# A decoder step on one core: the ninth and tenth weight buffers stay in turn until piece 80, and a fourth quad is written out

## What was changed

- `WIDE` goes from 40 to 80: pieces 40 to 79 take ten slots in turn as well, pieces from 80 on eight. The wait at L612 goes with it: piece n waits for n - 10 until piece 87, then for n - 8.
- `FIRST_QUADS` goes from 3 to 4: pieces 72 to 95 are written out for SP and PE, with single transfers of 2 MB, and the loop starts with the fifth quad, piece 96.
- Piece 16 comes in two transfers of 1 MB, both issued after the same wait for seven pieces used.
- The semaphore values follow: `halves_landed` has the slots 0, 1, 2, 3, 4 and 6, and `landed` counts on from `ODD`, the loads of a slot in the written quads.

```diff
-        WIDE = 4 * (NSLOT + 2)
-        FIRST_QUADS = 3
+        WIDE = 8 * (NSLOT + 2)
+        FIRST_QUADS = 4
...
         def halves_landed(j, n):
 
-            return 16 if n >= SPLIT and j <= 4 else 0
+            return 16 if n >= SPLIT and j in (0, 1, 2, 3, 4, 6) else 0
 
         def landed(q, n):
 
 
-            return 48 * q + 16 * (n // NSLOT) + halves_landed(n % NSLOT, SPLIT)
+            return 48 * q + (16 * (ODD + n // NSLOT + 1 - 3 * FIRST_QUADS) + halves_landed(n % NSLOT, SPLIT))
...
             fetch_columns(SPLIT + 4, 1, piece_slot(4)[:, 2 * D:4 * D])
-            for n in range(SPLIT + 5, FIRST_QUADS * PIECES * UNROLL):
+            sp.wait_ge(sem("piece_used"), 6)
+            fetch(SPLIT + 5)
+            for h in range(2):
+                sp.wait_ge(sem("piece_used"), 7)
+                fetch_columns(SPLIT + 6, h, piece_slot(6)[:, 2 * h * D:2 * (h + 1) * D])
+            for n in range(SPLIT + 7, FIRST_QUADS * PIECES * UNROLL):
 
                 sp.wait_ge(sem("piece_used"), n - (NSLOT if n >= WIDE + NSLOT else NSLOT + 2) + 1)
                 fetch(n)
```

## The program it belongs to

```python
for e in range(N_EXPERTS):                      # 32
    gu = ht @ w_gu[e] + b_gu[e]                 # (tokens, 1024) @ (1024, 2048)
    x_glu = jnp.minimum(gu[:, :D_EXPERT], SWIGLU_LIMIT)
    x_lin = jnp.clip(gu[:, D_EXPERT:], -SWIGLU_LIMIT, SWIGLU_LIMIT)
    act = x_glu * jax.nn.sigmoid(SWIGLU_ALPHA * x_glu) * (x_lin + 1.0)
    out = out + dense_gate[:, e:e + 1] * (act @ w_dn[e] + b_dn[e])
```

## Where the time went without the edit

| | us |
|---|---|
| median of 3 runs (1254.75 to 1255.7) | 1255.46 |
| the profiled execution | 1255.2 |
| its span, first to last instruction | 1253.5 |
| PE busy | 1230.0 |
| DVE busy | 432.5 |
| ACT busy | 220.1 |
| POOL busy | 31.7 |

### Its profile

How to read it: one execution, slowest core, us unless ns; L and a number is a source line. 1 busy time by engine, 2 the same in 40 slices (tenths; PEclk the granted TensorE clock), 3 DMA queues, 4 the chain that set the end, 5 groups by cost and what they waited for, 6 DMA issues and landing times.

```text
span 1253.5 us, 18197 instructions
## 1 busy us (share of the span) xinstructions
PE 1230.0 (98%) x7181; PEld 583.0 (47%) x7181; DVE 432.5 (35%) x1269; ACT 220.1 (18%) x457; POOL 31.7 (3%) x81
## 2 busy tenths in 40 slices
PE   9999999999999999999999999999999999999997
PEld 7888747866633333333334333333333333333332
DVE  5859792452322332222223322222222222222222
ACT  2441434221311111111111111111111111111112
POOL 4001100100000000000000000000000000000000
PEclk9999999999999999999999999999999999999999
DMA  9533468699999999999999999999999999999994
GB/s 312 175 101 122 160 217 323 221 421 390 401 400 426 424 429 426 419 428 427 428 433 430 432 433 428 431 429 435 435 430 431 428 435 435 431 425 428 427 425 185
DMA packets 49909, 470.52 MB, mean 375 GB/s; under 512 B 6460, under 2 KB 6845, under 8 KB 27181
## 3 DMA queue, kind: packets, MB, share of 16 engines
q1 hardware_dynamic: 45502, 458.71, 87.8%
q0 software_dynamic: 2560, 9.80, 2.3%
q10 hardware_dynamic: 1791, 1.19, 0.4%
HBM read 463.97 MB, written 6.29 MB: 375 GB/s over the span
## 4 chain that ended last, share of the span: by engine, by line
PE 84%; DMA 15%; DVE 0%; ACT 0%; issue 0%; SPq 0%; POOL 0%; DVEq 0%; POOLq 0%
PE banks L1298 47%; DMA ring<-in_w_gu 14%; PE banks L777 14%; PE banks L1393 5%; PE banks L1108 4%; PE banks L1376 2%; PE banks L1353 2%; PE banks L1365 1%; DMA region_m<-in_cache_mem_v 1%; PE banks L1190 1%; PE banks L842 1%; PE banks L875 0%; PE banks L1211 0%; PE banks L1510 0%; PE banks L950 0%; PE banks L1178 0%
## 5 line engine op out<-in xcount | busy, mean ns | idle before, releaser
L1298 PE MATMUL banks<-ring,region_p 128*64 128x512 f32 x2200 | 486.9, 595 | 9.5 <-DMA ring<-in_w_gu 9.1
L1298 PEld LDWEIGHTS banks<-ring,region_p 128*64 128x64 f32 x2200 | 152.8, 137 | 325.3 <-issue 307.4
L2514 DVE TENSOR_SCALAR region_p<-banks 128x512 f32<-128x512 f32 x31 | 21.4, 692 | 630.4 <-PE banks L1298 630.4
L1298 PE MATMUL banks<-region_m,region_p 128*64 128x512 f32 x736 | 164.2, 595 | 3.6 <-DMA region_m<-in_w_gu 3.6
L777 PE MATMUL banks<-hT,ring 128*128 128x264 f32 (+1 forms) x512 | 118.2, 387 | 0.0
L777 PEld LDWEIGHTS banks<-hT,ring 128*128 128x128 f32 x512 | 95.5, 190 | 16.2 <-ACT region_m L1703 0.8
L1298 PEld LDWEIGHTS banks<-region_m,region_p 128*64 128x64 f32 x736 | 51.1, 137 | 109.2 <-issue 101.4
L2480 DVE TENSOR_TENSOR xT<-xT,banks 128x264 f32<-128x264 f32 x248 | 89.5, 422 | 0.7
L1393 PE MATMUL banks<-region_p 64*128 64x264 f32 x496 | 82.1, 415 | 0.0
L1892 ACT COPY region_p<-banks 128x264 f32<-128x264 f32 x33 | 12.5, 379 | 345.8 <-PE banks L1365 345.8
L1393 PEld LDWEIGHTS banks<-region_p 64*128 64x128 f32 x496 | 52.0, 185 | 34.8 <-issue 30.4
(11 more groups left out here) (439 smaller groups left out, 883.8 us busy)
## 6 DMA issues: line engine op xcount, KB each, us to landing
ring<-in_w_gu SPq DMA_DIRECT2D x24, 4096.0 KB, 27.2
ring<-in_w_gu SPq DMA_DIRECT2D x40, 2048.0 KB, 16.1
ring<-in_w_dn SPq DMA_DIRECT2D x12, 4096.0 KB, 29.8
ring<-in_w_dn SPq DMA_DIRECT2D x20, 2048.0 KB, 17.0
region_m<-in_w_gu SPq DMA_DIRECT2D x8, 4096.0 KB, 27.2
region_m<-in_w_gu SPq DMA_DIRECT2D x14, 2048.0 KB, 18.2
region_m<-in_w_dn SPq DMA_DIRECT2D x8, 2048.0 KB, 19.8
region_m<-in_w_dn SPq DMA_DIRECT2D x4, 4096.0 KB, 29.8
```

What stands on the lines that cost most here:

```text
L1298: ins = pe.matmul(bank[n][u * SLOTS:(u + 1) * SLOTS, :], lhs, rhs, start=start, stop=stop)
L2514: dve.tensor_scalar(xg, bank[0][:, :], 7.0, None, ALU.min).then_inc(sem("glu_clipped"), 1)
```

## Timing with the edit

New time over old: 1.0021, so close to no change.

The changed kernel takes 1258.41 us (median of 10 runs, 1256.17 to 1259.97) against 1255.58 us before (10 runs, 1254.13 to 1260.38): ratio 1.0021, interval [1.0011, 1.0030], so between 1.4 and 3.8 us slower. The profiled execution after has a span of 1256.8 us and a time of 1258.53.

What follows compares the result with a forecast made beforehand. The prediction took the full weight stream, ending in piece 187's landing, as the bound; 0 for buffers, 1.6 for transfers and 1.3 for code gave +2.9 us, 1258.1 profiled and 1258.3 as median, range 1256.2 to 1260.0.

Steps and rivals of the forecast that it cites:

- The end is the landing of piece 187 plus 38.6: Last expert's second piece: PE waits for its landing at 1214.9; 38.6 us of untouched work follow to the span's end.
- Deeper buffers give 0: Pieces 48 to 87 issued up to two pieces earlier: the stream never ran dry, so the gain is 0.
- Transfers +1.6: Pieces 72 to 95 as singles instead of pairs, nine pieces newly in halves: +1.6 us, bounds 1.4 and 1.9.
- Code +1.3: PE's fourth quad written out brings five more 16 KB code fetches, which delay the weight stream by 1.3 to 1.4 us.
- Its place: Last quad: 24th to 26th code fetch near 1148, 1173, 1197; two late landings, near 1180 and 1203.
- The fetches hidden (1): Code fetches cost the weight stream nothing more, only transfers count: +1.6 us, time 1257.1; chance 0.24.
- The deep queue absorbs lateness (2): Between 500 and 760 the deeper queue makes fetch delays of 2.7 us vanish: -1.1 us, time 1254.4; chance 0.07.
- Every fetch dear (3): Each of five fetches in the loop's first pass costs 1.0: +7 to 8 us, time 1263; chance 0.05.
- The cut does not matter (4): The number of transfers has no price, only code counts: +1.3 us, time 1256.8; chance 0.09.

Runs made afterwards that it cites:

- narrow4: The changed kernel with WIDE back at 40, so only pieces up to 39 use ten slots; ratio to the kernel before 1.0021 [1.0012, 1.0030].
- quads2: The kernel before with two quads written out, the loop of pairs starting at piece 48; ratio to the kernel before 1.0021 [1.0012, 1.0030].
- split: The kernel before with each 4 MB pair of the loop issued as two 2 MB transfers; ratio to the kernel before 1.0038 [1.0025, 1.0052].
- code4: The kernel before with the fourth quad written out in PE's program only, SP's transfers unchanged; ratio to the kernel before 1.0009 [1.0000, 1.0018].
- before_again: Second execution of the unchanged kernel before, for one profile; 822.20 us from 40 MB landed to piece 187, against 822.28 in the first.
- code5: The kernel before with two more quads written out in PE's program only, SP's transfers unchanged; ratio to the kernel before 1.0014 [1.0005, 1.0023].

## Looking back

### Why the prediction was right

Forecast 1258.3, measured 1258.41; slower by 0.21%, forecast 0.23%. The terms were right; that the two times meet within 0.1 us is luck. The ten runs after spread over 3.8 us, the interval is 1.4 to 3.8 us, and of the 3.3 us between the two profiles 0.5 came from ahead of 40 MB, for which the sum had no term. On the measured way the change costs 2.95 and 2.77 us, against a forecast of 2.9. Point by point:

1. **The end is the landing of piece 187 plus 38.6.** Right: 1218.36, PE starts at 1218.38, 38.4 to the end. In both kernels PE starts on it within 0.1 us of its landing.
2. **Deeper buffers give 0.** Right: no gap was there to close (piece 48 lands 4.96 behind piece 47 after the change, as two halves), and narrow4 loses nothing by leaving them out. What dryness costs is shown by quads2: 2.9 us. "No gap" holds for the last share only: at piece 48 the leading shares of the kernel before did run out of work (above), which the landings don't show, and which changed no sum here.
3. **Transfers +1.6.** Right: 21 more at 0.072 are 1.5, and split confirms the price with 48 of them. Written as 0.04 for a single and 0.08 for two halves it was rounded a little high. The SP issues added are these 21 too, not 24.
4. **Code +1.3.** Right in size: +1.52 and +1.33 in lateness between the pairs of executions, and +1.31 in code4, where nothing else was changed. The five new fetches of the loop's first pass cost 0.17, forecast 0.15.
5. **Its place.** Half right. The 24th to 26th fetch came at 1153.7, 1178.9 and 1197.4 (forecast 1148, 1173, 1197), but they showed as one landing 1.44 late at 1203.6 and not as two of 1.0 and 0.4. I had taken a pattern of one execution, "one fetch in eight costs 1.0 and the one behind it 0.4", for a rule; the rule is the sum of a round, and the fetches that seemed to cost nothing were hidden behind a share that was later still.
6. **Rivals.** The fetches hidden (1): out by code4. The deep queue absorbs lateness (2): the changed kernel has 1.85 and 1.62 before piece 72, the kernel before 1.62 and 1.60; nothing was absorbed. Every fetch dear (3): out, five of them cost 0.17. The cut does not matter (4): out by split.

The Trainium skill (Runtime: NRT & Kernel Launch, Instruction fetch mechanics) calls the refills of PE's instruction memory mostly hidden, and says that kernels prefer full unrolling. For PE they are hidden here: it never waited for one. For a kernel that is bound by its weight stream they are not: a round of eight costs that stream about 1.5 us, and the loop, for which no fetch comes from 905 to 1107 us in the kernel after, is the cheaper form.

### What to carry to other kernels

When a queue of transfers is never empty, more buffers can't make it faster; look for the one landing that the end hangs on, and count what the edit puts into the stream before it: transfers, and code. Written-out code was paid for in the same stream here, in steps, and the passes of the loop that needed no fetch were not. A transfer lands with the last of its sixteen shares, so a small extra transfer on one engine shows only if that engine is already the last; look at the spread of the rises, not at the landings alone. Before joining transfers or moving a loop's start, compare each issue with the landing ahead of it: an issue that came 0.4 us after that landing cost 2.9 us.

### What the runs showed that I had not expected

- A transfer of 144 packets costs the full stream 0.072 us beside its bytes (2.41 us per MB), the same for 2 and 4 MB and within 0.01 us for 1 MB; 48 more cost 3.42 us.
- Each 16 KB fetch of code puts one of the sixteen shares of the transfers back by about 1.5 us. The landings show about 1.5 us per round of eight: behind one fetch in before_again and in both executions of the changed kernel, behind two in the kernel before, code4 and code5, in steps of 0.6 to 0.7 in narrow4. The places shift between executions, while the sum over 800 us repeats within 0.4 us.
- Joining 18 pairs of transfers saved 1.3 us and brought 0.7 to 1.05 us of new lateness; how it comes about stays open.
- The start of the weight stream varies by up to 5.6 us between executions (391.0 to 396.7 at 40 MB), more than the whole effect of the change.
